# Hybrid decoder layer on eight cores: the output projections of the last four tiles use four PSUM banks in turn, in an order of their own

## What was changed

From tile 28 on (`TAIL`) the halves of the output projection go to banks 0, 1, 2 and 5 in turn, and each waits for the last input projection, or for the scale of the half four before it. The steps from 28 on leave the common loop on every engine. On TensorE the spatial and window values of the next tile come before the first half, its memory values between the halves, and its transposes after the second; the window logits of tiles 30 and 31 both come in step 28. VectorE and ScalarE follow that order. The loop up to step 27 is the same work in the same order with its conditions resolved. On GpSimd the next tile's gate product always comes first. Cut to its core:

```diff
+TAIL = NT - 4
+    def out_bank(n, half):
+        return bk[B_D] if n < TAIL else bk[(B_PJ, B_PJ + 1, B_PJ + 2, B_D)[(2 * (n - TAIL) + half) % 4]]
@@ tensor, out_project
-            if n or half:
-                q.wait_ge(v_o, 2 * n + half)
+            i = 2 * n + half
+            if i == 0:
+                q.wait_ge(v_bias, 1)
+            elif n < TAIL:
+                q.wait_ge(v_o, i)
+            elif i < 2 * TAIL + 3:
+                q.wait_ge(a_pj, NS * GPS)
             else:
-                q.wait_ge(v_bias, 1)
+                q.wait_ge(v_o, i - 3)
+            o = out_bank(n, half)
@@ tensor, the steps
-        for step in range(-2, NT):
+        for step in range(-2, TAIL):
...
+        window_logits(TAIL + 2)
+        for step in range(TAIL, NT):
+            n, has_n = step + 1, step + 1 < NT
             if has_n:
+                spatial(n)
                 window_values(n)
+            if step == TAIL:
+                window_logits(TAIL + 3)
+            out_project(step, 0)
             if has_n:
                 mem_values(n)
+            out_project(step, 1)
             if has_n:
                 y_transposes(n)
@@ scalar (out_square and vector's out_scale read out_bank(n, half))
+        for n in range(TAIL + 2, NT):
+            window_exp(n, 0)
+            window_exp(n, 1)
+        for step in range(TAIL, NT):
+            out_square(step, 0)
+            out_square(step, 1)
@@ vector
+        for step in range(TAIL, NT):
+            n, has_n = step + 1, step + 1 < NT
+            if has_n:
+                spatial_out(n)
+                window_out(n)
+            if step == TAIL:
+                for i in range(TAIL + 2, NT):
+                    window_bias(i, 0)
+                    window_bias(i, 1)
+            if has_n:
+                mem_out(n)
+            out_scale(step, 0)
+            if has_n:
+                y_out(n)
+            out_scale(step, 1)
+            finish(step)
@@ gpsimd
+        for step in range(TAIL, NT):
+            if step + 1 < NT:
+                gate(step + 1)
+            out_rms(step)
```

More of the change, by code:

```diff
@@ L424, in out_project @@
                 q.wait_ge(d_wout[half], 16)
-            if n or half:
-                q.wait_ge(v_o, 2 * n + half)
-            else:
-                q.wait_ge(v_bias, 1)
+            i = 2 * n + half
[5 more added lines that the diff above has]
+                q.wait_ge(a_pj, NS * GPS)
+            else:
+                q.wait_ge(v_o, i - 3)
+            o = out_bank(n, half)
             for k in range(8):
-                r = q.matmul(out=bk[B_D][:], lhsT=yT[n % 3][:, k, :], rhs=wout_bf[:, k, half * 512:(half + 1) * 512],
+                r = q.matmul(out=o[:], lhsT=yT[n % 3][:, k, :], rhs=wout_bf[:, k, half * 512:(half + 1) * 512],
                              start=(k == 0), stop=(k == 7))
@@ L460, in tensor @@
         r.then_inc(p_bias, 1)
-        for step in range(-2, NT):
+        for step in range(-2, TAIL):
             s, part = (step + 4) // 4, step % 4
[L463 to L469, removed]
+            j, n = G_STEP[part], step + 1
+            window_logits(step + 2)
+            project(s, j)
+            if n >= 0:
                 spatial(n)
-            if has_b:
-                project(s, j + 1)
-            if has_b and part:
+            project(s, j + 1)
+            if part:
                 if s:
@@ L480, in tensor @@
                 out_project(step, 0)
+            if n >= 0:
+                window_values(n)
+            project(s, j + 2)
+            if n >= 0:
+                mem_values(n)
+            project(s, j + 3)
+            if part == 0:
+                mem_logits(s, 0)
+            if n >= 0:
+                y_transposes(n)
+            project(s, j + 4)
+            if step >= 0:
+                out_project(step, 1)
+            if part in (0, 3):
+                project(s, j + 5)
+        window_logits(TAIL + 2)
+        for step in range(TAIL, NT):
+            n, has_n = step + 1, step + 1 < NT
             if has_n:
+                spatial(n)
                 window_values(n)
-            if has_b:
-                project(s, j + 2)
+            if step == TAIL:
+                window_logits(TAIL + 3)
+            out_project(step, 0)
             if has_n:
                 mem_values(n)
[L487 to L490, removed]
+            out_project(step, 1)
             if has_n:
                 y_transposes(n)
[L493 to L498, removed]
     def scalar(q):
@@ L599, in out_square @@
                 q.wait_ge(a_sq2, 2 * n + half)
-            q.activation(out=junk[:], in_=bk[B_D][:], func=AF.Square,
+            q.activation(out=junk[:], in_=out_bank(n, half)[:], func=AF.Square,
                          accum_out=ss2[n % 2][:, half:half + 1]).then_inc(a_sq2, 1)
@@ L620, in scalar @@
         q.activation(out=esink[:], in_=esink[:], func=AF.Exp).then_inc(a_const, 1)
-        for step in range(-2, NT):
+        for step in range(-2, TAIL):
             s, part = (step + 4) // 4, step % 4
[L623 to L627, removed]
+            j = G_STEP[part]
+            window_exp(step + 2, 0)
+            window_exp(step + 2, 1)
+            if part:
                 if s:
@@ L632, in scalar @@
                     mem_exp(0, 2 * part - 3)
-            if has_b:
-                project(s, j)
-                project(s, j + 1)
+            project(s, j)
+            project(s, j + 1)
             if step + 8 < NT:
@@ L639, in scalar @@
                 out_square(step, 0)
[L640 to L645, removed]
+            project(s, j + 2)
+            project(s, j + 3)
+            if part == 0:
+                mem_exp(s, 0)
+            project(s, j + 4)
             if step >= 0:
                 out_square(step, 1)
-            if has_b and part in (0, 3):
+            if part in (0, 3):
                 project(s, j + 5)
+        for n in range(TAIL + 2, NT):
[4 more added lines that the diff above has]
+            out_square(step, 1)
     def vector(q):
@@ L784, in out_scale @@
                 q.wait_ge(v_fin, n)
-            q.tensor_tensor(out=tO[:, hs], in0=bk[B_D][:], in1=gpost[:, hs], op=ALU.mult).then_inc(v_o, 1)
+            q.tensor_tensor(out=tO[:, hs], in0=out_bank(n, half)[:], in1=gpost[:, hs], op=ALU.mult).then_inc(v_o, 1)
         def finish(n):
@@ L837, in vector @@
         q.tensor_copy(out=biasA[:], in_=bk[B_D][:]).then_inc(v_bias, 1)
[L838 to L841, removed]
+        for step in range(-2, TAIL):
+            s, part, n = (step + 4) // 4, step % 4, step + 1
+            if n >= 0:
                 spatial_out(n)
[L843 to L846, removed]
+            window_bias(step + 2, 0)
+            window_bias(step + 2, 1)
+            if part == 1:
                 stats(4 * s)
-            if has_n:
+            if n >= 0:
                 window_out(n)
@@ L854, in vector @@
                 normalise_x(step + 8)
-            if has_b and part == 1:
+            if part == 1:
                 vhat_out(4 * s)
                 stats(4 * s + 1)
-            elif has_b and part == 2:
+            elif part == 2:
                 stats(4 * s + 2)
                 stats(4 * s + 3)
-            elif has_b and part == 3:
+            elif part == 3:
                 gate_z(s, 0)
-            if has_b and part == 1:
+            if part == 1:
                 vhat_out(4 * s + 1)
-            elif has_b and part == 2:
+            elif part == 2:
                 vhat_out(4 * s + 2)
-            elif has_b and part == 3:
+            elif part == 3:
                 gate_z(s, 1)
-            if has_n:
+            if n >= 0:
                 y_out(n)
@@ L872, in vector @@
                 out_scale(step, 1)
-            if has_b and part == 2:
+            if part == 2:
                 vhat_out(4 * s + 3)
-            elif has_b and part == 3:
+            elif part == 3:
                 gate_z(s, 2)
@@ L954, in gpsimd @@
         rstd(1)
[L955 to L958, removed]
+        for step in range(-2, TAIL):
+            s, part, n = (step + 4) // 4, step % 4, step + 1
+            if part == 1:
                 rstd(4 * s)
-            if has_n and part != 3:
+            if n >= 0 and part != 3:
                 gate(n)
@@ L970, in gpsimd @@
                 out_rms(step)
-            if has_n and part == 3:
+            if n >= 0 and part == 3:
                 gate(n)
+        for step in range(TAIL, NT):
+            if step + 1 < NT:
+                gate(step + 1)
+            out_rms(step)
     with nc.Block() as block:
```

## What the kernel has to compute

```python
h = rms_norm(x, pre_norm_g)
a_u, a_v, sq, sk, sv, mq, z = split(h @ w_in)            # w_in: 1024 x 2816
y_a = chunked_spatial_gating(gelu(a_u), gelu(a_v), ...)  # 128-token chunks, 4 groups
y_b = sliding_window_attention(sq, sk, sv, ...)          # 4 q heads, 2 kv heads, window 128
y_c = memory_cross_attention(mq, mk, mv)                 # 4 heads, 256 memory tokens
y = concatenate([y_a, y_b, y_c]) * silu(z)
x = x + rms_norm(y @ w_out, post_norm_g)                 # w_out: 1024 x 1024
```

## Where the time went without the edit

| What | Value |
|---|---|
| median of 3 runs | 588.61 us (586.79 to 588.71) |
| profiled execution | 588.27 us, span of its slowest core 586.7 us |
| spans of the eight cores | 578.9 to 586.7 us |
| busy share of the span: PE, DVE, ACT, POOL | 88%, 60%, 58%, 28% |
| core 5, 520 to 530 us: PE busy, granted clock | 10.00 of 10 us, 1.00 |
| core 5, 530 to 540 us | 6.42 of 10 us, 0.83 |
| core 5, 550 to 560 us | 5.80 of 10 us, 0.63 |
| core 5, 570 to 580 us | 7.14 of 10 us, 0.51 |
| core 5, 580 to 587 us | PE 0.00 of 7 us |

### Its profile

One profiled execution on the slowest core, in us unless ns is written; L12 is line 12 of the kernel. 1 busy time (PEld: TensorE's weight loads), 2 busy tenths in 40 slices (PEclk: granted clock), 3 DMA queues, 4 the chain that ended last, 5 costly groups with the idle time before them and its releaser, 6 DMA issues.

```text
span 586.7 us, 11719 instructions; the slowest of 8 cores (578.9 to 586.7 us)
## 1 busy us (share of the span) xinstructions
PE 514.9 (88%) x3220; PEld 249.4 (43%) x3220; DVE 353.0 (60%) x984; ACT 338.8 (58%) x580; POOL 166.5 (28%) x284
## 2 busy tenths in 40 slices
PE   0664958899999999999999999999999999996663
PEld 0323533345444544454445444544454445442220
DVE  0512532746775687668765786588657865774442
ACT  2312226757776776677667775777677756663110
POOL 6302200222423232323232333233323332323220
PEclk9987868999999999999999999999999999998766
DMA  8999991433544244434443444344444321121221
GB/s 193 209 238 215 201 166 21 109 95 111 130 137 130 104 138 134 126 108 130 135 126 115 127 128 131 120 127 127 127 126 125 93 90 73 58 89 72 73 72 72
DMA packets 53153, 71.88 MB, mean 123 GB/s; under 512 B 30945, under 2 KB 39265, under 8 KB 53090
## 3 DMA queue, kind: packets, MB, share of 16 engines
q1 hardware_dynamic: 43730, 62.22, 34.9%
q0 software_dynamic: 9360, 8.91, 11.2%
HBM read 56.44 MB, written 16.78 MB: 125 GB/s over the span
## 4 chain that ended last, share of the span: by engine, by line
PE 80%; DMA 9%; DVE 4%; issue 3%; ACT 2%; POOL 1%; DVEq 0%; ACTq 0%; POOLq 0%; SPq 0%
PE bk L271 37%; PE bk L431 21%; PE bk L278 8%; DMA sb_wmem_bf<-wmem 8%; PE bk L287 2%; PE bk L364 2%; PE bk L416 1%; PE bk L407 1%; PE bk L376 1%; DVE sb_tO L785 1%; PE bk L353 1%; PE bk L324 1%; PE bk L330 1%; DVE sb_vhat L711 1%; DVE sb_hT L669 1%
## 5 line engine op out<-in xcount | busy, mean ns | idle before, releaser
L271 PE MATMUL bk<-sb_hT,sb_win_bf 128*128 128x512 bf16 x1088 | 258.5, 382 | 4.4 <-DVE sb_hT L669 1.6
L271 PEld LDWEIGHTS bk<-sb_hT,sb_win_bf 128*128 128x128 bf16 x1088 | 100.0, 98 | 112.5 <-issue 12.7
L431 PE MATMUL bk<-sb_wout_bf,sb_yT 128*128 128x512 bf16 x512 | 131.8, 404 | 10.7 <-DVE sb_tO L785 7.4
L785 DVE TENSOR_TENSOR sb_tO<-bk,sb_gpost 128x512 f32<-128x512 f32 x64 | 43.9, 687 | 68.0 <-ACT sb_junk L600 67.9
L431 PEld LDWEIGHTS bk<-sb_wout_bf,sb_yT 128*128 128x128 bf16 x512 | 49.8, 102 | 78.4 <-issue 30.5
L600 ACT ACTIVATE sb_junk<-bk 128x512 bf16<-128x512 f32 x64 | 38.2, 597 | 67.1 <-PE bk L431 67.0
L278 PE MATMUL bk<-sb_win_bf,sb_hT 128*128 128x512 bf16 x256 | 63.0, 391 | 3.4 <-DMA sb_win_bf<-win 3.4
L913 POOL TENSOR_TENSOR sb_yT<-sb_tA,sb_gu 128x512 bf16<-128x512 f32 x32 | 51.2, 1599 | 47.2 <-DVE sb_tA L730 38.0
L510 ACT ACTIVATE sb_xs<-sb_xa 128x1024 bf16<-128x1024 f32 x35 | 36.9, 1056 | 22.9 <-DMA sb_xa<-mem 12.2
L791 DVE SCALAR_TENSOR_TENSOR sb_xd<-sb_tO,sb_r,sb_xd 128x1024 f32<-128x1024 f32 x32 | 41.0, 1281 | 13.3 <-POOL sb_r L926 11.7
L921 POOL TENSOR_SCALAR sb_r<-sb_ss 128x1 f32<-128x1 f32 x32 | 10.0, 313 | 131.3 <-ACT sb_junk L600 131.3
(11 more groups left out here) (85 smaller groups left out, 606.0 us busy)
## 6 DMA issues: line engine op xcount, KB each, us to landing
sb_xd<-x SPq DMA_DIRECT2D x32, 512.0 KB, 3.3
out<-sb_xd SPq DMA_DIRECT2D x32, 512.0 KB, 2.8
sb_xa<-x SPq DMA_DIRECT2D x31, 512.0 KB, 4.1
sb_win_bf<-win POOLq DMA_DIRECT2D x4, 1024.0 KB, 57.3
sb_xa<-mem SPq DMA_DIRECT2D x4, 512.0 KB, 15.8
sb_wout_bf<-wout POOLq DMA_DIRECT2D x2, 1024.0 KB, 38.4
sb_win_bf<-win POOLq DMA_DIRECT2D x1, 1280.0 KB, 20.6
sb_wmem_bf<-wmem POOLq DMA_DIRECT2D x1, 1024.0 KB, 47.7
```

What stands on the lines that cost most here:

```text
L271: r = q.matmul(out=o[:], lhsT=win_bf[:, k, col:col + P], rhs=hT[s % 2][:, k, :], start=(k == 0), stop=(k == 7))
L431: r = q.matmul(out=bk[B_D][:], lhsT=yT[n % 3][:, k, :], rhs=wout_bf[:, k, half * 512:(half + 1) * 512], start=(k == 0), stop=(k == 7))
L785: q.tensor_tensor(out=tO[:, hs], in0=bk[B_D][:], in1=gpost[:, hs], op=ALU.mult).then_inc(v_o, 1)
```

## Measured

The kernel now needs 3.0% less time.

The kernel takes 570.77 us (median of 4 runs, 569.89 to 571.28) where before takes 588.66 us (median of 4, 586.79 to 588.77). The ratio is 0.9702, with a 95% interval of 0.9679 to 0.9724: 17.9 us faster. Some executions come out slower because the cores of one die show a lower granted clock; all medians and differences from here on leave these out.

What follows compares the result with a forecast made beforehand. One bank, emptied by each half's scale, was taken to bound the last four tiles. Tile 28 to 543.0, 29 and 30 to 559-562, 31 to 564-570.5, plus 7.2: span 571-577.7. Taking 12 us off: 576.5 us, range 572.5 to 581.

Steps and rivals of the forecast that it cites:

- The failed step: the clock: Last four tiles: slowest core mostly sees half clock, so 12 us taken from 9 to 15.5 us off, giving 576.5 us.
- The forecast's sum: Last four tiles plus 7.2 us give 571 to 577.7 us of span, against 586.7.
- case of full clock: Tiles 29 and 30: about 8 us each at full clock, against about 9.5 at half clock.
- The waits: Last four tiles: with four banks no half waits for the scale; finish and spatial output on DVE then set the pace.
- 543.0: Time at which tile 28 ends, its first half still starting at about 535.8 behind the gate product.
- 1.3 plus 3.6 to 7.1: Tile 31: 1.3 us for the transposed product, then two halves back to back in 3.6 to 7.1 us.
- the tail: After the last half: last square, root, finish and store stay, 7.2 us to the end of the span.
- My best case: Low end of the summed span: 571 us, 15.5 us off the 586.7 of before.
- The other side: Last four tiles: DVE and GpSimd chain holds 11 to 12 us, transposes expose 2 us more for three; 595 us; slower 0.02.

## Looking back

### Why the prediction was right about the waits and wrong about the clock

**Main cause.** The change gave 17.9 us (588.66 to 570.77), and it gave them in two nearly equal parts, both in the last four tiles. One part is shorter waits: the halves of TensorE's output projection (a tile has two, of 8 matmuls each) no longer stand behind VectorE's scale of the half before, nor behind the transposes that wait for the memory output. The other part is TensorE's clock, which fell to its lower level between the matmuls of before and with the shorter waits stays at the upper one from 543 us on. On the slowest core the stretch from the first to the last of the eight halves fell from 43.6 to 24.9 us. With the kernel before left as it was and only its waits filled with matmuls that nobody reads, the stretch took 33.7 us and the kernel 580.19 us beside 588.28: 9.9 us of clock, and 8.8 us of waits on top of it. The traces of before and after give the same shares without that run: the matmuls of the eight halves fell from 25.8 to 16.4 us, 9.4 less, and what lies between them from 17.8 to 8.5 us, 9.3 less. Tile 28's two halves still took 2.67 and 2.60 us; on a core whose clock was up from the first half on, with two banks in place of four, the stretch took 23.2 us.

**The failed step: the clock.** I forecast 576.5 us, on the ground that the slowest core mostly sees half clock in the last 50 us, as it had before (0.63 from 550 to 560 us, 0.51 from 570 to 580). That took the clock as given, while it was a result of the waits that the change removes. The forecast's sum had a case of full clock too, 571 us of span or about 573 us of time: 3.5 of the 5.7 us between 576.5 and 570.77 come from not taking it. After the change every half from 543 us on ran in 1.89 us on the slowest core, where before four of the eight took 3.57 and three 3.00 to 3.38, and the granted clock was 0.97 and 1.00 in the two stretches of 10 us from 540 on. The eight halves took 16.4 us of matmuls and not 25.8. The Trainium skill, "TensorE: Matmul & The Clock Gate", section "Part 1: The HAM clock gate", states the two levels of 1.2 and 2.4 GHz and 426.7 against 215.7 ns from one 512-column matmul to the next; the traces agree, with eight in 3.57 us (0.43 us apart) and in 1.89 us (0.22 apart). The same page, under "A second HAM failure mode: psum-queue depth-cycling", tells of a kernel whose short idles between groups of matmuls made the clock swing; the trace of before agrees, with 1.89 us for the half at 547.07 and 3.57 us for the next, behind idle times of 1.21 and 2.37 us:

```profile
550.41 0.40 PE L407 MATMUL bk<-sb_mvaug,sb_wmem_bf 128*128 128x65 bf16 x8 [1.21 <-DVE sb_tA L730]
...
553.18 0.58 PE L416 MATMUL bk<-sb_ident_bf,sb_ybc 128*128 128x128 bf16 x4 [2.37 <-DVE sb_ybc L764]
553.77 3.57 PE L431 MATMUL bk<-sb_wout_bf,sb_yT 128*128 128x512 bf16 x8
...
564.98 0.38 PE L416 MATMUL bk<-sb_ident_bf,sb_ybc 128*128 128x128 bf16 x4 [1.67 <-DVE sb_ybc L764]
565.58 3.00 PE L431 MATMUL bk<-sb_wout_bf,sb_yT 128*128 128x512 bf16 x8 [0.21 <-DVE sb_tO L785]
```

**The waits: right for the kernel after, too simple for the one before.** The forecast had every half of before stand behind the scale of the half in front of it. The lines above show another case: the second half of tile 29 starts right behind the transposes, and these wait 2.37 us for the memory output. So do the second halves of tiles 28 and 30, whose transposes wait 1.67 us and which then wait 0.21 us for the scale. So with four banks alone the kernel came down by only 8.4 us. For the kernel after, the forecast said that no half would wait for its bank any more, and that finish, spatial output and memory values would then set the pace of a tile. The trace after shows just this chain: finish at 544.39, spatial output at 545.59, memory values at 546.85, second half at 547.11. I had put the memory values 5.6 us behind the earlier tile's last half; they came 5.2 us behind it (541.68 to 546.85). So a tile took 7.3 us where I had about 8 at full clock and 9.5 at half.

**The sum, term by term.** Tile 28 ended at 541.7 us, not 543.0; tiles 29 and 30 took 7.3 us each, not 8 to 9.5; tile 31 took 4.75 us, where I had 1.3 plus 3.6 to 7.1; the tail took 7.2 us as forecast. 541.7 + 2 x 7.3 + 4.75 + 7.2 is 568.3, the measured span. My best case had 571 of span: it was still 2.7 us too slow, 1.3 in tile 28 and 1.4 in the two after it. The forecast does not say where its 543.0 comes from. It fits two halves at half clock behind a start at 535.8 (2 x 3.57 is 7.1 us); they took 2.67 and 2.60 us behind a start at 536.15, so this term too is the clock. What is left is the pace: 7.3 us a tile in place of 8.

**What neither part does alone.** With the four banks alone, in the old order, the kernel took 581.08 us beside 589.48: there the second half stands behind the transposes, which wait 2.37 us for the memory output. With the new order alone, in one bank, it took 583.67 us beside 589.48: there the second half waits 1.76 us for the scale, that stands behind the memory output on DVE. In both of these runs the clock still fell in some of the waits (halves of 3.62 and 3.26 us), though less than before: the eight halves took 19.9 and 19.3 us of matmuls where before had 25.8. Together the two parts gave 17.3 us in the same comparison, beside 8.4 and 5.8 alone; the 3.1 us beyond their sum are no more than the intervals of these runs allow for (3 us to either side for each of the two alone), so that the parts help each other is not shown. The number of four banks is not what matters: with two, one for each half, the ratio was 0.9699 against 0.9702.

**The other side.** The chance that the chain over DVE and GpSimd would hold a tile at its 11 to 12 us was priced at 595 us. It did not come about: the transposes did move behind the second half, but what they expose, the transposed product on DVE, cost TensorE an idle time of only 0.70 to 0.92 us in a tile.

### What to carry to other kernels

Where TensorE idles between bursts, a removed wait can pay twice: once for itself, and once for the matmuls around it, which take 1.89 us in place of 3.57 for eight if the clock stays up. Before forecasting, ask whether the low clock in the rows is a given or comes from the very waits that the change removes, and sum the case of full clock as a likely one if the change closes a good part of the gaps (here those between the halves fell from 17.8 to 8.5 us). Filling the waits of the old kernel with matmuls that nobody reads separates the two shares in one run, if the time between the real matmuls is then seen to be no shorter. And where an accumulator bank and the order of the work both hold a stage, undo each alone: here each gave a third to a half, and two banks did what four did.

### What the runs showed of the hardware

The same program on the eight cores of one chip showed quite different clocks in the last tiles of before. The windows of core 4, the fastest:

```profile
550.00:560.00 10.00, 5.55 (x31) 2.73 (x32) 5.00 (x12) 1.37 (x4) 1.73 (x4) 0.83 0.18 61
560.00:570.00 10.00, 4.72 (x28) 2.10 (x30) 4.84 (x10) 1.38 (x4) 2.26 (x4) 1.00 0.37 125
```

Those of core 5, the slowest:

```profile
550.00:560.00 10.00, 5.80 (x27) 2.47 (x28) 4.37 (x12) 0.69 (x2) 3.04 (x4) 0.63 0.31 107
560.00:570.00 10.00, 6.70 (x35) 2.67 (x33) 5.04 (x13) 1.38 (x4) 1.44 (x2) 0.67 0.29 105
```

Core 5 had 0.63 and 0.67 where core 4 had 0.83 and 1.00. The eight halves of core 5 took 25.8 us of matmuls in 43.6 us, those of core 4 18.5 us in 37.7 (its trace lacks two of the 64 matmuls), and the spans were 586.7 and 578.9 us: of the spread of 7.8 us between the cores 5.9 lie in this stretch, whose matmuls differ by about 7, and 1.9 in its start. After, the spread is 4.4 us. The slowest core's span fell by 18.4 us and the mean of the eight by 17.7. A single idle time did not decide the level: with the new order in one bank, the half at 554.00 and the half at 563.25 each stood behind a wait of 1.76 us, and took 1.89 and 3.26 us. What decides between them was not tried.
